# A chunk distance of 1,152 bytes in place of 1,056 for the normalised rows of a decoder step on one core

## The chip, the cores and the metric

The kernel runs on one core of a Trainium2 chip. The metric is the device time of one launch in microseconds (us). The kernel before took 1597.1 us in the median of three runs (1595.67, 1597.10 and 1597.43 us), a spread of 0.11%.

## The reference, cut to what matters

One inference step of a four-layer decoder: 256 prompt positions and 8 sample tokens go through the same weights, in float32. Every layer is `x += mixer(rmsnorm(x)); x += swiglu(rmsnorm(x))`, and a last rmsnorm closes the step. The mixer is a spatial gating MLP in layers 0 and 3, gated linear attention in layer 1, and block-sparse softmax attention in layer 2.

```python
def rms_norm(x, g):
    x32 = x.astype(jnp.float32)
    y = x32 * lax.rsqrt(jnp.mean(x32 * x32, axis=-1, keepdims=True) + EPS)
    return (y * g.astype(jnp.float32)).astype(x.dtype)

def swiglu(h, w_up, w_down):
    g, u = jnp.split(h @ w_up, 2, axis=-1)
    return (jax.nn.silu(g) * u) @ w_down

for i in range(DEPTH):          # D_MODEL = 1024, DEPTH = 4, D_FF = 2816
    hp, hs = rms_norm(xp, norm_mix[i]), rms_norm(xs, norm_mix[i])
    ...                         # mixer i % 3, with its projections w_in and w_out
    xp = xp + swiglu(rms_norm(xp, norm_ffn[i]), w_up[i], w_down[i])
    xs = xs + swiglu(rms_norm(xs, norm_ffn[i]), w_up[i], w_down[i])
```

What matters here are the products that start from a normalised row: `h @ w_in` in each mixer and `h @ w_up` in each swiglu, eight in all. The other large products (`w_out`, `w_down`) start from activations.

## The kernel before, in words

The activations lie transposed: a feature on each of 128 partitions, and along the partition the 264 tokens (256 + 8, `TOK`). 1,024 features are eight such chunks (`DC = 8`), so `x`, `xh` and `xl` are tiles of 128 x 8 x 264 numbers of 4 bytes. A chunk is 1,056 bytes long, and the next one begins right behind it.

Products are made to nearly float32 accuracy out of three products in the format fp32r. A number is split into a high and a low part. For the weights, ScalarE makes `whi` (line 464) and VectorE `wlo` (line 472) out of `raw`, which SyncE loads from HBM in pieces of 1 MB, two slots in turn. For the rows, ScalarE writes `xh`, the row times its gain, rounded (line 627), and VectorE writes `xl`, what rounding left (line 620). The division by the root mean square comes later, when a result leaves its bank.

`tile_mms` makes one output tile of 128 features by 264 tokens. For each chunk c of the contraction it issues three pairs of weight load and matmul: `whi` by `xh` (line 498), `whi` by `xl` (line 500), `wlo` by `xh` (line 502). The 128 x 128 piece of the weight is the stationary operand and the 264 columns of the row tile are the moving one. A tile with eight chunks is 24 pairs. The function has two kinds of callers. `pe_project` and its sisters in the mixers take `xh` and `xl`; `pe_out` takes `acth` and `actl`, tiles of 128 x 24 x 264 with the same chunk distance of 1,056 bytes, in pieces of eight chunks, the last one of six for `w_down` (22 chunks in all). Layer 1 has besides these a small product for its gate, eight chunks of three matmuls with only 16 weight columns (line 1398), which reads `xh` and `xl` too.

TensorE's order is written out by hand: tile after tile, each behind a wait for its piece of weights (`w_lo`) and for a free bank (`bank_read`). Between the layers' halves it waits for the new rows, chunk by chunk, on `xl_done`.

Where tiles lie in SBUF is fixed by `sb`, which hands out addresses one behind the other in the order of the calls, rounded up to 32 bytes. By its arithmetic `xh` begins at byte 74,240 of the partition, `xl` at 82,688, `acth` at 113,664 and `actl` at 139,008; all four are multiples of 128. Several short-lived tiles of layer 2 are laid over the bytes of `xh` and `xl` with `over`, at fixed distances from their start.

Of the kernel before, what the change touches and what calls it, by code (L numbers as in the profile page):

```python
# [26 lines left out]
F32R = mybir.dt.float32r  # L27
# [5 lines left out]
P = 128  # L33
D = 1024
DC = D // P
SEQ = 256
NSAMP = 8
TOK = SEQ + NSAMP
NBLK = SEQ // P
DEPTH = 4  # L40
EPS = 1e-6
# [112 lines left out]
def build(nc, A):  # L154

    ph = make_plan()
    with ExitStack() as ctx:
# [11 lines left out]
        def sb(name, shape, dt=F32):  # L169

            size = int(np.prod(shape[1:])) * 4
            start_of[name] = top[0]
            top[0] += -(-size // 32) * 32
            return nc.alloc_sbuf_tensor_at(name, shape, dt, offset=start_of[name])
# [7 lines left out]
        whi = sb("whi", [P, SLOTS, KC, PW], F32R)  # L182
        wlo = sb("wlo", [P, SLOTS, KC, PW], F32R)
        x = sb("x", [P, DC, TOK])
        xh = sb("xh", [P, DC, TOK], F32R)
        xl = sb("xl", [P, DC, TOK], F32R)
        tbuf = sb("tbuf", [P, BANKS, TOK])
        gbuf = sb("gbuf", [P, BANKS, TOK])
        gs = sb("gs", [P, 2, TOK])
        abuf = sb("abuf", [P, 2, TOK])  # L190
# [13 lines left out]
        lncols = sb("lncols", [P, 4 * HC])  # L204
        stats = sb("stats", [P, NBLK, 6, 6])
        moments = sb("moments", [P, NBLK, 2])
        lnstd = sb("lnstd", [P, NBLK])
        lninv = sb("lninv", [P, NBLK])
        lnshift = sb("lnshift", [P, NBLK])
        small = sb("small", [P, 16])  # L210
        eps = sb("eps", [P, 1])
        softs = sb("softs", [P, 2, 3, NBLK, 2])
        rinv_t = sb("rinv_t", [P, NBLK + 1])
# [2328 lines left out]
```

How the kernel before makes its waits and increments, by code:

```python
def need(eng, sem, value):  # L77
    if not isinstance(value, int) or value > 0:
        eng.wait_ge(sem, value)
# [41 lines left out]
    def wait(self, eng, name):  # L122
        eng.wait_ge(self.sem, self.number[name])
# [334 lines left out]
        def split_hi(act, landed, used, slot, half, k):  # L458
            act.wait_ge(raw_landed[slot], landed)
            need(act, mm_done, used)
            side = slice(half * P, half * P + P)
            act.activation(whi[:, slot, 0:k, side], raw[:, slot, 0:k, side], ACT.Copy)\
                .then_inc(w_hi, 1)
# [1 line left out]
        def split_lo(dve, number, slot, half, k):  # L467
            dve.wait_ge(w_hi, number)
            side = slice(half * P, half * P + P)
            dve.tensor_tensor(wlo[:, slot, 0:k, side], raw[:, slot, 0:k, side],
                              whi[:, slot, 0:k, side].bitcast(F32), ALU.subtract)\
                .then_inc(w_lo, 1)
# [34 lines left out]
        def sum_squares(pe, norm):  # L509
            if norm in SQUARED:
                pe.wait_ge(x_sq_done, DC * (SQUARED[norm] + 1))
                need(pe, rms_done, norm)
                squares = [x_sq[:, c, :] for c in range(DC)]
                if norm:
                    pe.wait_ge(sq_added, (ADDED - 1) * SQUARED[norm])
                    squares[0:ADDED] = [sqsum[:, :]]
                for c, square in enumerate(squares):
                    mm = pe.matmul(SS[:, 0:TOK], ones[:, 0:P], square, start=(c == 0),
# [8 lines left out]
        def turn_tile(pe, turn, func, j):  # L528
            pe.wait_ge(func_done, func + 1)
            need(pe, unturned, 2 * (turn - 1))
```

## Time and profile before

| | |
|---|---|
| median of three runs | 1597.1 us |
| profiled execution, first to last instruction (span) | 1601.2 us |
| its time around the span | the profile holds none |
| TensorE: busy, instructions | 1555.5 us (97%), 12,500 matmuls |
| weight loads | 1507.2 us (94%) |
| VectorE, ScalarE, GpSimd busy | 1050.0, 804.2, 106.4 us |
| mean granted TensorE clock | 0.986 of full speed |

A matmul's busy time runs from its start to its modelled end, and matmuls overlap: one of them is shown with about 284 ns, while the next one starts long before that. The distance from start to start is what tells the pace.

### The profile page before, as it was taken

How to read it: one execution, taken by the hardware profiler on the slowest of the kernel's cores; microseconds unless marked ns; L12 is line 12 of the kernel's file. 1: busy time of each engine (PE TensorE's matmuls, PEld its weight loads, DVE VectorE, ACT ScalarE, POOL GpSimd, SP SyncE). 2: the span in 40 equal slices, each digit the busy share in tenths (PEclk: the TensorE clock that was granted, in tenths of full speed). 3: DMA queues.
4: the chain of work that ended last, by engine and by line, in shares of the span. 5: the costliest groups of instructions: out<-in, count | busy, mean ns of one | idle time of the engine just before them, and what ended most of it. 6: DMA issues, size and time to landing. Idle time of an engine off the chain costs nothing.

```text
span 1601.2 us, 32321 instructions
## 1 busy us (share of the span) xinstructions
PE 1555.5 (97%) x12500; PEld 1507.2 (94%) x12500; DVE 1050.0 (66%) x1636; ACT 804.2 (50%) x1296; POOL 106.4 (7%) x137
## 2 busy tenths in 40 slices
PE   7999999999999999999999799999999999999998
PEld 5999999999998899999988579999999999999998
DVE  4578756666656567775558757666567786576654
ACT  4566545444453456564345546444355754454442
POOL 1000011000210000000220000000110000200000
PEclk9999999999998999999999899999999999999999
DMA  5444555555564348886667615555554445555553
GB/s 191 157 160 135 162 181 184 183 183 177 165 196 140 126 146 264 290 278 206 240 235 277 239 61 179 182 183 171 193 189 159 146 149 182 185 177 179 179 178 103
DMA packets 268085, 292.66 MB, mean 183 GB/s; under 512 B 6068, under 2 KB 260404, under 8 KB 267982
## 3 DMA queue, kind: packets, MB, share of 16 engines
q1 hardware_dynamic: 264860, 283.32, 53.5%
q0 software_dynamic: 2544, 7.83, 1.4%
q8 instruction: 72, 1.18, 0.3%
q14 instruction: 31, 0.25, 0.0%
q10 hardware_dynamic: 578, 0.08, 0.0%
HBM read 282.99 MB, written 8.22 MB: 182 GB/s over the span
## 4 chain that ended last, share of the span: by engine, by line
PE 89%; DVE 4%; ACT 3%; DMA 2%; issue 1%; SPq 0%; POOL 0%; DVEq 0%; POOLq 0%; ACTq 0%
PE banks L498 26%; PE banks L500 26%; PE banks L502 26%; ACT whi L464 2%; DVE wlo L472 1%; PE banks L965 1%; PE banks L2088 1%; PE banks L1449 1%; PE banks L956 1%; DMA raw<-in_w_in_c 1%; PE banks L519 1%; PE banks L2222 0%; DMA raw<-in_w_in_b 0%; PE banks L2259 0%; DMA raw<-in_w_in_a 0%
## 5 line engine op out<-in xcount | busy, mean ns | idle before, releaser
L464 ACT ACTIVATE whi<-raw 128x1024 fp32r<-128x1024 f32 (+1 forms) x480 | 500.7, 1044 | 628.3 <-PE banks L502 542.5
L472 DVE TENSOR_TENSOR wlo<-raw,whi 128x1024 fp32r<-128x1024 f32 (+1 forms) x480 | 580.7, 1211 | 340.6 <-ACT whi L464 340.2
L498 PE MATMUL banks<-xh,whi 128*128 128x264 f32 x2560 | 742.5, 290 | 5.2 <-DVE xl L620 4.4
L500 PE MATMUL banks<-xl,whi 128*128 128x264 f32 x2560 | 728.0, 284 | 0.0
L502 PE MATMUL banks<-xh,wlo 128*128 128x264 f32 x2560 | 727.4, 284 | 0.0
L498 PEld LDWEIGHTS banks<-xh,whi 128*128 128x128 f32 x2560 | 485.3, 190 | 9.3 <-DVE xl L620 5.3
L500 PEld LDWEIGHTS banks<-xl,whi 128*128 128x128 f32 x2560 | 485.6, 190 | 0.8 <-issue 0.5
L502 PEld LDWEIGHTS banks<-xh,wlo 128*128 128x128 f32 x2560 | 482.7, 189 | 0.0
L498 PE MATMUL banks<-acth,whi 128*128 128x264 f32 x1216 | 346.2, 285 | 1.5 <-DVE actl L1707 1.5
L500 PE MATMUL banks<-actl,whi 128*128 128x264 f32 x1216 | 345.4, 284 | 0.0
L502 PE MATMUL banks<-acth,wlo 128*128 128x264 f32 x1216 | 345.1, 284 | 0.0
L498 PEld LDWEIGHTS banks<-acth,whi 128*128 128x128 f32 x1216 | 229.9, 189 | 2.1 <-DVE actl L1707 1.9
L500 PEld LDWEIGHTS banks<-actl,whi 128*128 128x128 f32 x1216 | 229.7, 189 | 0.0
L502 PEld LDWEIGHTS banks<-acth,wlo 128*128 128x128 f32 x1216 | 228.7, 188 | 0.0
L705 POOL TENSOR_TENSOR sq<-x 128x264 f32 x40 | 26.1, 653 | 741.5 <-DVE x L612 741.0
L1141 DVE TENSOR_TENSOR tbuf<-banks,rinv 128x264 f32<-128x264 f32 x96 | 41.0, 427 | 30.1 <-PE banks L502 29.4
L627 ACT ACTIVATE xh<-x,cols 128x264 fp32r<-128x264 f32 x64 | 32.5, 510 | 55.6 <-DVE x L612 53.2
L620 DVE SCALAR_TENSOR_TENSOR xl<-x,cols,xh 128x264 fp32r<-128x264 f32 x64 | 42.9, 671 | 17.7 <-ACT xh L627 17.5
L758 DVE TENSOR_TENSOR tbuf<-banks,rinv 128x264 f32<-128x264 f32 x88 | 37.9, 431 | 24.9 <-PE banks L502 24.7
L771 DVE TENSOR_TENSOR abuf<-banks,gs 128x264 f32<-128x264 f32 x88 | 37.9, 430 | 22.2 <-PE banks L502 22.0
L708 POOL TENSOR_TENSOR sqsum<-sqsum,sq 128x264 f32<-128x264 f32 x40 | 46.6, 1166 | 3.1
L612 DVE TENSOR_TENSOR x<-x,banks 128x264 f32<-128x264 f32 x64 | 27.0, 422 | 18.4 <-PE banks L502 18.0
(325 smaller groups left out, 1080.0 us busy)
## 6 DMA issues: line engine op xcount, KB each, us to landing
raw<-in_w_up SPq DMA_DIRECT2D x88, 1024.0 KB, 4.9
raw<-in_w_in_a SPq DMA_DIRECT2D x48, 1024.0 KB, 5.0
raw<-in_w_down SPq DMA_DIRECT2D x32, 1024.0 KB, 5.0
raw<-in_w_out_a SPq DMA_DIRECT2D x24, 1024.0 KB, 5.0
raw<-in_w_down SPq DMA_DIRECT2D x16, 768.0 KB, 4.3
raw<-in_w_in_b SPq DMA_DIRECT2D x12, 1024.0 KB, 5.1
raw<-in_w_in_c SPq DMA_DIRECT2D x12, 1024.0 KB, 5.2
states<-in_state_gla SPq DMA_DIRECT2D x8, 512.0 KB, 6.2
```

What stands on the lines that cost most here:

```text
L464: act.activation(whi[:, slot, 0:k, side], raw[:, slot, 0:k, side], ACT.Copy)\
L472: dve.tensor_tensor(wlo[:, slot, 0:k, side], raw[:, slot, 0:k, side], whi[:, slot, 0:k, side].bitcast(F32), ALU.subtract)\
L498: pe.matmul(bank[:, 0:TOK], whi[:, slot, c, side], rh[:, c0 + c, :], start=(c0 + c == 0), stop=False)
L500: pe.matmul(bank[:, 0:TOK], whi[:, slot, c, side], rl[:, c0 + c, :], start=False, stop=False)
L502: mm = pe.matmul(bank[:, 0:TOK], wlo[:, slot, c, side], rh[:, c0 + c, :], start=False, stop=(c0 + c == depth - 1))
L612: dve.tensor_tensor(chunk(x, m), chunk(x, m), ps[j % BANKS][:, 0:TOK], ALU.add).then_inc(bank_read, 1)
L620: dve.scalar_tensor_tensor(out=xl[:, m, :], in0=x[:, m, :], scalar=cols[:, gain + m:gain + m + 1], in1=xh[:, m, :].bitcast(F32), op0=ALU.m ...
L627: act.activation(xh[:, m, :], x[:, m, :], ACT.Copy, scale=cols[:, gain + m:gain + m + 1])\
L708: pool.tensor_tensor(sqsum[:, :], sqsum[:, :], sq[:, :], ALU.add).then_inc(sq_done, 1)
L758: dve.tensor_tensor(tbuf[:, j, :], ps[j][:, 0:TOK], rinv[:, :], ALU.mult)\
L771: dve.tensor_tensor(abuf[:, j, :], ps[2 + j][:, 0:TOK], gs[:, j, :], ALU.mult)\
L1141: dve.tensor_tensor(tbuf[:, j, :], ps[j][:, 0:TOK], rinv[:, :], ALU.mult)\
```

## The change

The tiles `xh` and `xl` get rows of 288 numbers (1,152 bytes, nine times 128) in place of 264. The kernel goes on with views of their first 264 columns under the old names, so every use stays as it was written, and the last 24 numbers of each chunk are never written or read.

```diff
@@ -36,6 +36,7 @@
 SEQ = 256
 NSAMP = 8
 TOK = SEQ + NSAMP
+ROW = 288
 NBLK = SEQ // P
@@ -182,8 +183,9 @@
         x = sb("x", [P, DC, TOK])
-        xh = sb("xh", [P, DC, TOK], F32R)
-        xl = sb("xl", [P, DC, TOK], F32R)
+        xh_rows = sb("xh", [P, DC, ROW], F32R)
+        xl_rows = sb("xl", [P, DC, ROW], F32R)
+        xh, xl = xh_rows[:, :, 0:TOK], xl_rows[:, :, 0:TOK]
         tbuf = sb("tbuf", [P, BANKS, TOK])
         gbuf = sb("gbuf", [P, BANKS, TOK])
         gs = sb("gs", [P, 2, TOK])
```

No instruction is added, dropped or moved on any engine: what each engine executes reads the same before and after but for the line numbers. What differs are addresses. `xh` begins where it began. Its chunks 0 and 4 began at multiples of 128 bytes already (4 x 1,056 = 33 x 128); chunks 1 and 5 began 32 bytes behind one, 2 and 6 began 64 behind, 3 and 7 began 96 behind. `xl` begins 768 bytes later, and everything allocated after it 1,536 bytes later (twelve times 128). The top of the allocation goes from 226,560 to 228,096 bytes, under the limit of 229,344.

## Rows read from the trace of the kernel before

**Rows 1.** The page: TensorE's busy time, and the chain that ended last.
```profile
PE 1555.5 (97%) x12500; PEld 1507.2 (94%) x12500; DVE 1050.0 (66%) x1636; ACT 804.2 (50%) x1296; POOL 106.4 (7%) x137
...
PE 89%; DVE 4%; ACT 3%; DMA 2%; issue 1%; SPq 0%; POOL 0%; DVEq 0%; POOLq 0%; ACTq 0%
```
**Rows 2.** The page's costliest groups: busy us, mean ns, idle before and its releaser.
```profile
L498 PE MATMUL banks<-xh,whi 128*128 128x264 f32 x2560 | 742.5, 290 | 5.2 <-DVE xl L620 4.4
L500 PE MATMUL banks<-xl,whi 128*128 128x264 f32 x2560 | 728.0, 284 | 0.0
L502 PE MATMUL banks<-xh,wlo 128*128 128x264 f32 x2560 | 727.4, 284 | 0.0
```
**Rows 3.** Windows: length, busy of PE, PEld, DVE, ACT, POOL, granted clock, DMA.
```profile
672.96:699.06 26.10, 26.10 (x218) 26.10 (x217) 20.08 (x37) 15.11 (x26) 0.00 (x0) 1.00 0.83 274
803.43:806.22 2.79, 2.79 (x13) 2.69 (x12) 1.97 (x2) 1.73 (x3) 1.60 (x4) 0.50 0.67 228
```
**Rows 4.** TensorE's timeline, start and length in us: chunks 0 to 7, next tile.
```profile
672.96 0.28 PE L498 MATMUL banks<-xh,whi 128*128 128x264 f32 x1
...
673.32 0.28 PE L498 MATMUL banks<-xh,whi 128*128 128x264 f32 x1
...
673.68 0.29 PE L498 MATMUL banks<-xh,whi 128*128 128x264 f32 x1
...
674.05 0.28 PE L498 MATMUL banks<-xh,whi 128*128 128x264 f32 x1
...
674.40 0.28 PE L498 MATMUL banks<-xh,whi 128*128 128x264 f32 x1
...
674.76 0.28 PE L498 MATMUL banks<-xh,whi 128*128 128x264 f32 x1
...
675.13 0.28 PE L498 MATMUL banks<-xh,whi 128*128 128x264 f32 x1
...
675.49 0.29 PE L498 MATMUL banks<-xh,whi 128*128 128x264 f32 x1
...
675.86 0.28 PE L498 MATMUL banks<-xh,whi 128*128 128x264 f32 x1
...
699.06 0.28 PE L498 MATMUL banks<-xh,whi 128*128 128x264 f32 x1
```
**Rows 5.** The same view, gate product: chunks 0, 1, 4, 5, and what follows.
```profile
459.77 0.28 PE L1398 MATMUL banks<-xh,rank_hi 128*16 128x264 f32 x1
...
460.13 0.28 PE L1398 MATMUL banks<-xh,rank_hi 128*16 128x264 f32 x1
...
461.21 0.28 PE L1398 MATMUL banks<-xh,rank_hi 128*16 128x264 f32 x1
...
461.58 0.28 PE L1398 MATMUL banks<-xh,rank_hi 128*16 128x264 f32 x1
...
462.66 0.28 PE L498 MATMUL banks<-xh,whi 128*128 128x264 f32 x1
```
**Rows 6.** The same view, layer 1's down product: eight chunks, twice six, the next.
```profile
739.66 0.28 PE L498 MATMUL banks<-acth,whi 128*128 128x264 f32 x1
...
742.56 0.28 PE L498 MATMUL banks<-acth,whi 128*128 128x264 f32 x1
...
746.91 0.28 PE L498 MATMUL banks<-acth,whi 128*128 128x264 f32 x1
```
**Rows 7.** The same view, where the granted clock was 0.50.
```profile
804.46 0.42 PE L498 MATMUL banks<-xh,whi 128*128 128x264 f32 x1
804.68 0.42 PE L500 MATMUL banks<-xl,whi 128*128 128x264 f32 x1
```
**Rows 8.** The writers of the rows, by line: duration in ns min/median/max.
```profile
L627 ACT ACTIVATE xh<-x,cols x64: 497/515/520, 11.7 to 1400.5; 128x264 fp32r<-128x264 f32 x64
```
**Rows 9.** The same view, VectorE's part, and who waited for it (us, times).
```profile
L620 DVE SCALAR_TENSOR_TENSOR xl<-x,cols,xh x64: 478/522/1055, 12.3 to 1401.1; 128x264 fp32r<-128x264 f32 x64
...
  PEld banks L498: 5.3, 4
  PE banks L498: 4.4, 3
```

## The prediction

> **What bounds the kernel now.** I began with the page's busy times and its chain of waits [rows 1]. TensorE is busy for 97% of the span and holds 89% of the chain that ended last; no other engine has more than 4% of the chain. So the time is TensorE's stream of matmuls, and a change counts only if it alters the pace of that stream or a wait in it. The groups by line [rows 2] say how much of the stream reads the tiles of this change: 3 lines x 2,560 = 7,680 of the 12,500 matmuls have `xh` or `xl` as the moving operand, which is 320 tiles of 24 (and 24 more belong to the gate product of line 1398). Their idle time is 5.2 us before line 498 and nothing at the other two.
>
> The mean of 284 to 290 ns in those rows is not the pace, since matmuls overlap. The pace is read from the timeline, start to start. One tile's first matmul starts at 672.96 and the next tile's at 675.86; the ninth tile after it starts at 699.06 [rows 4]. That is 26.10 us for 9 x 24 = 216 matmuls, 120.8 ns each, at a granted clock of 1.00 and with TensorE busy for the whole window [rows 3]. A tile takes 2.90 us.
>
> **The change, part by part.** It adds, drops and moves no instruction. Three things differ: where chunks 1, 2, 3, 5, 6 and 7 of `xh` and `xl` begin when TensorE reads them, where the same chunks begin when ScalarE and VectorE write them, and the addresses of all tiles behind `xl`.
>
> First, the reads, the only large term. It is 320 tiles x 6 chunks x 3 = 5,760 matmuls whose moving operand now begins at a multiple of 128 bytes (for `xl`, too, counted from its new start). The trace of before shows such reads already, since chunks 0 and 4 of every tile begin at one. So I look at whether these two go faster than their neighbours in the same tile, behind the same weights and at the same clock. The starts of line 498 give, chunk by chunk from 0 to 7: 0.36, 0.36, 0.37, 0.35, 0.36, 0.37, 0.36 and 0.37 us for three matmuls each [rows 4]. Chunks 0 and 4 take 0.72 us together; a quarter of the tile is 2.90 / 4 = 0.725 us. The quickest chunk is number 3, which begins 96 bytes behind a multiple of 128. In the gate product, which reads the same two tiles at the same addresses, chunk 0 takes 460.13 - 459.77 = 0.36 us and chunk 4 takes 461.58 - 461.21 = 0.37 us, and all eight take 462.66 - 459.77 = 2.89 us, 0.361 each [rows 5]. In one place the aligned chunks are a hair quicker than the mean, in the other a hair slower, and both differences are no larger than the 0.01 us to which the rows are rounded. An effect of the start would have the same sign at both, so I read the small pattern as belonging to the place in the stream and not to the address.
>
> A third reading has another mix. A piece with six chunks of `acth` has chunks 0 to 5 of the pattern, two aligned of six in place of two of eight. The tile with eight chunks takes 742.56 - 739.66 = 2.90 us, that is 2.90 / 24 = 0.1208 us a matmul; two with six take 746.91 - 742.56 = 4.35 us, or 4.35 / 36 = 0.1208 us [rows 6]. With a larger share of aligned reads the pace is the same. There is also a reason in the arithmetic: a chunk of 1,056 bytes touches nine blocks of 128 bytes whether it begins at 0, 32, 64 or 96 behind a multiple (1,056, 1,088, 1,120 and 1,152 bytes end in the ninth block each time). If blocks of 128 bytes had a price, their number would not fall. The term is taken as 0 us. Its bounds from the rows are priced with the rivals: -6.4 us from rows 4 and +9.6 us from rows 5.
>
> The Trainium skill has a rule that speaks against the purpose of such padding: its page "SBUF — State Buffer", section "Door 1: The DMA port swizzle", gives SBUF lines of 16 bytes. All chunks began at multiples of 32 bytes before, so by that rule, too, nothing is gained. No run so far shows those 16 bytes.
>
> Second, the writers. `xh` is written 64 times in 497 to 520 ns [rows 8], `xl` 64 times in 478 to 1,055 ns [rows 9]. Take the whole spread of the first for an effect of the address: 23 ns x 64 = 1.5 us for `xh`. For `xl` I take the same 23 ns, since the long ones among them reach to twice the short and no alignment of one operand explains that; another 1.5 us. Both lie beside TensorE's tiles nearly always: what TensorE waits for on `xl` is 5.3 us in 4 waits of weight loads and 4.4 us in 3 waits of matmuls, two records of about the same waits [rows 9]. On the path there are then at most a few of the 128 instructions at 23 ns, about 0.1 us. I take 0, with bounds of -1.5 and +1.5 us.
>
> Third, the tiles behind `xl`. They move by 1,536 bytes, twelve times 128, so each keeps its place within 128 (and within 512) bytes. `acth` and `actl`, the other large moving operands, keep both distance and alignment. No row shows a price for such a move, and the tiles now at different addresses run at the same pace: 0.1208 us for `xh` and for `acth` [rows 4, 6]. I take 0, with +-0.5 us.
>
> The sum is 0 + 0 + 0 = 0 us. Made against the profiled execution, 1601.2 us stays 1601.2 us. That execution's span is 4.1 us longer than the median of the runs, 1597.1 us; the profile gives no time around the span. The difference belongs to both kernels alike, so the forecast for the runs is 1597.1 us. A measurement of this kernel can tell 0.2% (3.2 us) from no change.
>
> **Rivals.** Rival A, faster: aligned starts really are quicker by what rows 4 show. With eight aligned chunks a tile would take 4 x 0.72 = 2.88 in place of 2.90 us. 320 x 0.02 = 6.4 us less, 1590.7 us. For it: chunks 0 and 4 are not above the tile's mean there. Against it: chunk 3, and rows 5 with the other sign.
>
> Rival B, faster by far: misaligned starts are what keeps the stream from its full pace. At the granted clock of 0.50 (1.2 GHz) a matmul starts 0.22 us after the one before [rows 3, 7], for 264 columns one a cycle. Half of that is 0.110 us, and at the clock of 1.00 (2.4 GHz) the rows show 0.1208. If the padding took this away, 7,680 x 0.0108 = 83 us would go and the kernel would take 1514 us. Against it: chunks 0 and 4 would have to show 0.33 us already, and they show 0.36 and 0.36. The Trainium skill, "TensorE: Matmul & The Clock Gate", section "Back-to-back issue gap", has 264 / 2.4 + 2.5 = 112.5 ns for a matmul on its own at full clock; the trace does not agree, with 120.8 ns. By that page 8.3 ns of every matmul here are still to be explained, an estimated 64 us for 7,680 of them, or 1533 us if the padding took them all. The 16 weight columns of line 1398 run at the same pace as 128 [rows 5], so the weight load isn't the explanation.
>
> Rival C, slower: aligned starts are the bad ones. The weight chunks in `whi` and `wlo` lie 1,024 bytes apart and begin at a multiple of 128 every time. Were a weight load and the moving read disturbed by each other when both begin at the same place within 128 bytes, this would strike a quarter of the reads before and all of them after. The price is from rows 5, where the aligned chunks take 0.73 for two: eight take 2.92 in place of 2.89 us, 320 x 0.03 = 9.6 us more, 1606.7 us. It decides the result once an aligned matmul is slower than another by 3.2 / 5,760 = 0.6 ns. Against it: rows 4, where the aligned chunks are not above the mean, and rows 6, where the larger share of them changes nothing.
>
> Rival D: the change doesn't do what it says. The start of `xl` moves with it, and it is still a multiple of 128 (83,456 = 652 x 128), so it does. What is left of this case is a change of addresses that acts elsewhere, and by the third part it stays within 0.2%.
>
> **How the numbers follow.** No change (the forecast, D with it) gets 0.86, A 0.07, B 0.01 and C 0.06. So faster by over 0.2% is 0.08, within 0.2% is 0.86, slower by over 0.2% is 0.06. The range for 8 times in 10: the likeliest case fills it alone, and its own width is the spread of the runs, 1595.7 to 1597.4, with 1.5 + 1.5 + 0.5 = 3.5 us of the small bounds on either side, 1592.2 to 1600.9. I set 1593 to 1601.
>
> **What would show it.** In the profile after: nine tiles in a row in 26.10 us at a granted clock of 1.00, and line 498's starts 0.35 to 0.37 us apart for each chunk, in the same pattern with chunk 3 the quickest. That the pattern stays although all starts are now alike would prove it to be no matter of addresses. A tile of 2.88 us would be A, one of 2.64 us B, one of 2.92 us or more C. If the tiles keep 2.90 us and the time moves all the same, it must be in the waits between the halves of layers, in the writers (line 627's 497 to 520 ns should close up if the address matters to it) or in the stretches at half the clock, and my second or third part was wrong.

## The result, and the profile after

The changed kernel took 1601.89 us in the median of five runs (1599.32 to 1603.13), the kernel before 1597.1 us. The ratio is 1.0036 with a 95% interval of 1.0023 to 1.0048: slower by 0.36%, some 5.7 us (the medians themselves are 4.8 us apart). The forecast was 1597.1 us and no change, in a range of 1593 to 1601.

The runs of the changed kernel lie 2.1 us above their spans (1601.89 us and a span of 1599.8). By the same 2.1 us the profiled execution of before, span 1601.2, was an execution of about 1603 us, slower than every timed run of it. So the two spans can't be compared as they stand. The page of the changed kernel: busy time and chain, then the costliest groups.

```profile
PE 1555.4 (97%) x12500; PEld 1508.4 (94%) x12500; DVE 1050.7 (66%) x1636; ACT 804.0 (50%) x1296; POOL 105.1 (7%) x137
...
PE 90%; DVE 4%; ACT 3%; DMA 1%; issue 1%; SPq 0%; DVEq 0%; ACTq 0%
...
L500 PE MATMUL banks<-xh,whi 128*128 128x264 f32 x2560 | 744.5, 291 | 5.5 <-DVE xl L622 4.7
L502 PE MATMUL banks<-xl,whi 128*128 128x264 f32 x2560 | 729.9, 285 | 0.0
...
```

The chain has the shares of [rows 1] to within 1%, and the groups of [rows 2] stand as they did (lines are numbered 2 higher now), but each matmul on `xh` or `xl` is shown 1 ns longer. That small number is the trace of the result. TensorE's timeline of the changed kernel shows it plainly: the starts of the first six chunks of one tile, and of the tile nine further on (columns as in [rows 4]).

```profile
630.26 0.28 PE L500 MATMUL banks<-xh,whi 128*128 128x264 f32 x1
...
630.62 0.28 PE L500 MATMUL banks<-xh,whi 128*128 128x264 f32 x1
...
630.98 0.29 PE L500 MATMUL banks<-xh,whi 128*128 128x264 f32 x1
...
631.35 0.29 PE L500 MATMUL banks<-xh,whi 128*128 128x264 f32 x1
...
631.72 0.28 PE L500 MATMUL banks<-xh,whi 128*128 128x264 f32 x1
...
632.08 0.28 PE L500 MATMUL banks<-xh,whi 128*128 128x264 f32 x1
...
656.54 0.28 PE L500 MATMUL banks<-xh,whi 128*128 128x264 f32 x1
...
1342.15 0.28 PE L500 MATMUL banks<-acth,whi 128*128 128x264 f32 x1
...
1368.25 0.28 PE L500 MATMUL banks<-acth,whi 128*128 128x264 f32 x1
```

Nine tiles take 656.54 - 630.26 = 26.28 us in place of 26.10 [rows 3, 4]: 2.92 us a tile, not 2.90. The last two rows are tiles on `acth` and `actl`, which the change only moved by 1,536 bytes: 1368.25 - 1342.15 = 26.10 us for nine, as before. With 320 tiles on `xh` and `xl` the first is 320 x 0.02 = 6.4 us, against 5.7 us measured. (Compared one by one in the two traces, 287 tiles on `xh` and `xl` that ran at a granted clock of 1.00 in both take 5.1 us longer together, 17.8 ns each in the mean, and 148 on `acth` and `actl` 0.05 us longer. 320 x 0.0178 is 5.7 us.) Over the same stretch TensorE was busy throughout at a granted clock of 1.00, with the DMA share of before (window of the changed kernel):

```profile
630.26:656.54 26.28, 26.28 (x219) 26.28 (x217) 18.47 (x33) 15.15 (x25) 0.00 (x0) 1.00 0.83 273
```

Why the profiled execution of before was long nevertheless is in its clock. Its mean granted clock was 0.986, that of the changed kernel 0.990. From these an estimate is 2 x 0.014 x 1601.2 = 45 us at half clock against 32 us. In 13 us more at half clock, where a pair of load and matmul takes 0.220 us in place of 0.121, 13 x 0.45 = 5.8 us are lost, about what sets that execution above the runs. In the window 488 to 500 us, first of the kernel before, then of the changed one, the granted clock was 0.57 and 0.86:

```profile
488.00:500.00 12.00, 12.00 (x66) 10.54 (x65) 5.36 (x8) 0.47 (x2) 0.00 (x0) 0.57 0.38 130
```
```profile
488.00:500.00 12.00, 11.85 (x92) 10.76 (x92) 7.22 (x14) 2.03 (x3) 0.00 (x0) 0.86 0.42 141
```

In those 12 us the one execution did 66 matmuls and the other 92. Nothing ties these lengths to either kernel: in the eight runs of the kernel before that were made with e1, the mean granted clock went from 0.988 to 0.993.

The writers did not change: line 629 (627 before) takes 494 to 518 ns, line 622 (620 before) 479 to 1,054 ns, and what TensorE's weight loads wait for on `xl` is 5.7 us in place of 5.3 [rows 8, 9]:

```profile
L629 ACT ACTIVATE xh<-x,cols x64: 494/515/518, 11.7 to 1398.2; 128x264 fp32r<-128x264 f32 x64
...
L622 DVE SCALAR_TENSOR_TENSOR xl<-x,cols,xh x64: 479/520/1054, 12.3 to 1398.8; 128x264 fp32r<-128x264 f32 x64
...
```

### The profile page after: what moved, and what is told of

It reads as the page before. It is cut to its first block, busy times and chain, and to the rows that moved or that the text cites. A ratio compares the mean times of both kernels' runs of the same rounds, so it can differ in the third digit from the quotient of the medians.

```text
span 1599.8 us, 32321 instructions
## 1 busy us (share of the span) xinstructions
PE 1555.4 (97%) x12500; PEld 1508.4 (94%) x12500; DVE 1050.7 (66%) x1636; ACT 804.0 (50%) x1296; POOL 105.1 (7%) x137
## 4 chain that ended last, share of the span: by engine, by line
PE 90%; DVE 4%; ACT 3%; DMA 1%; issue 1%; SPq 0%; DVEq 0%; ACTq 0%
PE banks L500 27%; PE banks L502 27%; PE banks L504 27%; ACT whi L466 2%; PE banks L967 1%; DVE wlo L474 1%; PE banks L2090 1%; PE banks L1451 1%; PE banks L958 1%; DMA raw<-in_w_in_c 1%; PE banks L521 1%; PE banks L2224 0%; DVE xl L622 0%; PE banks L2261 0%; DMA raw<-in_w_in_a 0%
## 5 line engine op out<-in xcount | busy, mean ns | idle before, releaser
L801 ACT ACTIVATE gbuf<-tbuf 128x264 f32<-128x264 f32 x88 | 36.1, 410 | 4.8 <-DVE tbuf L760 4.0
```

The lines of the kernel that those rows point to most:

```text
L801: act.activation(gbuf[:, j, :], tbuf[:, j, :], ACT.Silu).then_inc(func_done, 1)
```

## The experiments

The pace is read as above: nine tiles on `xh` and `xl` in a row, at a granted clock of 1.00, somewhere behind 630 us, and nine tiles on `acth` behind 1,340 us. Three theories stood at the start. **S**: the start of a moving chunk within 64 bytes sets its price. **M**: equal chunks of `xh` and `xl` get in each other's way when they lie a multiple of 1,024 bytes apart. **W**: the weight load and the moving read of the same time disturb each other, by where both stand. Each edit is against the changed kernel unless it says otherwise.

### e1: all starts 32 bytes behind a multiple of 128

```diff
+        top[0] += 32
         xh_rows = sb("xh", [P, DC, ROW], F32R)
         xl_rows = sb("xl", [P, DC, ROW], F32R)
+        top[0] += 96
```

> Chunk distance 1,152 bytes as in the changed kernel, but xh and xl both begin 32 bytes behind a multiple of 128 (and what follows keeps its place within 128). Every chunk then begins 32 bytes behind a multiple of 64. Theory S (the start within 64 bytes sets the pace: a read that begins at a multiple of 64 costs 1.67 ns more than the mean and one that begins 32 behind 0.83 to 1.67 ns less): a tile on xh and xl takes 2.88 us, 9 tiles 25.92 us, and the kernel about 1591 us. Theory M (xh and xl chunks at the same place within 1,024 bytes get in each other's way): 2.92 us, 9 tiles 26.28, about 1602 us. Theory W (a chunk distance of a multiple of 128 gets in the way of the weight load, whatever the start): 2.92 us a tile.

```profile
630.85 0.29 PE L502 MATMUL banks<-xh,whi 128*128 128x264 f32 x1
...
657.25 0.29 PE L502 MATMUL banks<-xh,whi 128*128 128x264 f32 x1
```

Nine tiles in 26.40 us, 2.933 each, and 1606.62 us a run, a ratio of 1.0064 (1.0044 to 1.0085) to the kernel before. Theory S, which wanted 2.88, falls. So does the idea that an aligned start is the bad one: this layout has none and is the slowest of all. Theories M and W both wanted 2.92 and are too low by 0.013 us.

### e2 and e3: the distance between xh and xl

e2 moves `xl` by 256 bytes in the changed kernel:

```diff
         xh_rows = sb("xh", [P, DC, ROW], F32R)
+        top[0] += 256
         xl_rows = sb("xl", [P, DC, ROW], F32R)
```

> The changed kernel with xl 256 bytes further, so that chunk c of xh and of xl no longer lie a multiple of 1,024 bytes apart (9,216 before this edit, 9,472 now); all starts stay multiples of 128. Theory S: 2.92 us a tile, 9 tiles 26.28 us. Theory M: back to 2.90 us, 9 tiles 26.10. Theory W: 2.92 us.

e3 moves it by 768 bytes in the kernel before:

```diff
         xh = sb("xh", [P, DC, TOK], F32R)
+        top[0] += 768
         xl = sb("xl", [P, DC, TOK], F32R)
```

> The kernel before (chunk distance 1,056 bytes) with xl 768 bytes further, so that chunk c of xl lies 9,216 = 9 x 1,024 bytes behind chunk c of xh, as in the changed kernel. Theory S: 2.90 us a tile, 9 tiles 26.10. Theory M: 2.92 us, 9 tiles 26.28. Theory W: 2.90 us.

First e2, then e3:

```profile
632.37 0.28 PE L501 MATMUL banks<-xh,whi 128*128 128x264 f32 x1
...
658.65 0.28 PE L501 MATMUL banks<-xh,whi 128*128 128x264 f32 x1
```
```profile
632.43 0.28 PE L499 MATMUL banks<-xh,whi 128*128 128x264 f32 x1
...
658.53 0.28 PE L499 MATMUL banks<-xh,whi 128*128 128x264 f32 x1
```

26.28 us with the distance broken and 26.10 us with it made: theory M falls both ways. One run each took 1604.15 and 1595.74 us, beside 1595.64 for the kernel before on the same chip. e3 also clears the 768 bytes by which the change moves `xl`.

### e4: only xh padded

```diff
-        xl_rows = sb("xl", [P, DC, ROW], F32R)
-        xh, xl = xh_rows[:, :, 0:TOK], xl_rows[:, :, 0:TOK]
+        xl = sb("xl", [P, DC, TOK], F32R)
+        xh = xh_rows[:, :, 0:TOK]
```

> Only xh has the distance of 1,152 bytes; xl has 1,056. Two of three matmuls read xh. Theory S: the price of 20 ns a tile goes by reads, two thirds of it: 2.913 us a tile, 9 tiles 26.22 us. Theory M (only chunk 0 of the two coincides within 1,024 bytes): 2.90 to 2.903 us, 9 tiles 26.10 to 26.12. Theory W: two thirds of the reads keep step with the weights, 26.22 us.

```profile
630.64 0.29 PE L500 MATMUL banks<-xh,whi 128*128 128x264 f32 x1
...
656.98 0.29 PE L500 MATMUL banks<-xh,whi 128*128 128x264 f32 x1
```

26.34 us, 2.927 a tile, and 1603.69 us in one run. Half of the change costs more than the whole: 27 ns a tile in place of 20. No theory wanted that. It rules out any account in which a read has a price by where it starts, by one rule for both tiles, and the prices add up: such an account has to put the price of `xh` alone at two thirds of the whole. (That padding `xl` would by itself make a tile 7 ns quicker is not excluded by this run; `xl` alone was never padded.)

### e5: TensorE alone

The decoder is left out, and with it every product of the reference; nothing runs but TensorE. Each set is 96 pairs, four tiles in the order of `tile_mms`, from a source line of its own, at the addresses given:

```python
    ...
    add("as_before")                              # xh 74240, xl 82688, 1,056 apart; whi 33024, wlo 49408, 1,024 apart
    add("as_after", xl=83456, d=1152)
    add("as_start32", xh=74272, xl=83488, d=1152)
    add("as_xh_only", xl=83456, d=1152, dl=1056)
    add("w16_before", wc=16)                      # 16 weight columns
    add("w16_after", xl=83456, d=1152, wc=16)
    add("w64_before", wc=64)
    add("w64_after", xl=83456, d=1152, wc=64)
    for s in (0, 32, 64, 96, 16, 4):
        add(f"fix_s{s}", xh=74240 + s, xl=74240 + s, d=0)
    ...
```

> No part of the decoder: TensorE alone, with every other engine idle, runs 37 sets of 96 pairs of weight load and fp32r matmul, each set from one source line, at the addresses of the four layouts run so far and at others (a fixed moving chunk at several starts; weight chunks of 16 or 64 columns; other chunk distances; 128 to 512 moving columns). Theory W (the weight load and the moving read of the same time disturb each other in SBUF, by where both stand): the real layouts keep their paces of 120.8, 121.7, 122.2 and 122.0 ns with nothing else running, and with 16 weight columns the difference between the layouts of before and after is gone, as in the gate product (2.889 and 2.884 us for 24). Theory O (the other engines' reads and writes in SBUF disturb the moving read): alone, all layouts run at one pace, near half of the 220 ns of half clock plus some 2 ns, 112 ns. Theory A (start of the moving chunk within 128 bytes alone): the sets with one fixed chunk at starts 0, 32, 64 and 96 differ among themselves, whether the weights move or stand still.

The chain of waits of this kernel has a row for each set: start and length in us, line, pairs. Lines 189 to 196 are the first eight sets of the list, lines 197 and 198 the fixed chunk at 0 and at 32.

```profile
37.64 11.60 PE banks L189 x96
49.24 11.67 PE banks L190 x96
60.91 11.73 PE banks L191 x96
72.64 11.71 PE banks L192 x96
84.35 11.55 PE banks L193 x96
95.90 11.62 PE banks L194 x96
107.52 11.57 PE banks L195 x96
119.10 11.53 PE banks L196 x96
130.63 11.53 PE banks L197 x96
142.15 11.72 PE banks L198 x96
```

Divided by 96 the first four are 120.8, 121.6, 122.2 and 122.0 ns, to 0.1 ns the paces of the kernels before and after, of e1 and of e4 (2.90, 2.92, 2.933 and 2.927 us by 24). The whole difference is there with ScalarE, VectorE and GpSimd idle and a DMA share of 0.00 from 40 to 400 us: theory O falls, and the cause is inside TensorE's own two reads. The last two rows show one moving chunk read over and over, 120.1 ns at a multiple of 128 and 122.1 ns 32 bytes behind it. On that the start matters, as theory A had said, with the aligned one among the quick ones, against what the change as a whole did. But it is no rule that aligned is best. 16 bytes behind a multiple of 128 the fixed chunk is as quick (120.1 ns, line 201), and with the weight chunk standing still too, starts at 0, 32, 64 and 96 gave 121.3, 122.1, 121.0 and 121.6 ns (lines 203 to 206), the third the quickest; the first of these ran at 120.1 ns when e6 had it again. With 64 weight columns the order of before and after turns round (11.57 and 11.53 us); with 16 it stays (11.55 and 11.62), where theory W had wanted the difference gone. So the size of the weight load takes part, but a short load does not take the effect away.

### e6 and e7: moving the weights, on TensorE alone

Same kernel, other sets. e6 moves the weight tiles, `xl` or both; e7 repeats the layouts of before and after with the weights 0 to 112 bytes further, each twice in two orders.

> As the run before (no part of the decoder, TensorE alone), 76 sets of 96 pairs: the layout of before, of after and others with the weight tiles, xl, or both moved by 4 to 512 bytes, and other distances between weight chunks. Theory W (weight load and moving read disturb each other by where both stand): moving only the weights by 16 to 96 bytes changes the pace of the layouts of before (120.83 ns) and after (121.64), in both directions, within the band of 120.0 to 122.2 ns seen so far, and some feasible layout reaches 120.0. Theory A' (only the moving starts matter, in some joint pattern): sets that differ in the weights alone run at one pace.

> No part of the decoder: TensorE alone, 77 sets of 96 pairs. The layouts of before and after with the weight tiles moved by 0 to 112 bytes, each twice and the second time in another order. Theory W with a pace fixed by the addresses: each layout has the same pace both times (120.83 for before, 121.64 for after, 120.07 for after with the weights 16 bytes further), and moving weights and rows together by the same bytes leaves the pace. Theory H (the addresses leave several lasting rhythms, and what ran before picks one): some layouts run at two paces, as after with the weights 32 bytes further did (121.22 in one run, 123.21 in the next).

From e6, the layout of after with the weights 16 and 32 bytes further (lines 257, 258):

```profile
679.86 11.56 PE banks L257 x96
691.42 11.83 PE banks L258 x96
```

From e7: before and after unmoved (181, 182), after with the weights 8 (186), 16 (190), 32 (198) and 64 (202) bytes further; before with the weights 32 bytes further (197); after with weights and rows both 64 bytes further (214); and after unmoved once more, later and in the other order (246).

```profile
37.40 11.60 PE banks L181 x96
49.00 11.67 PE banks L182 x96
...
95.76 11.55 PE banks L186 x96
...
142.32 11.73 PE banks L190 x96
...
224.45 11.61 PE banks L197 x96
236.06 11.84 PE banks L198 x96
...
282.87 11.63 PE banks L202 x96
...
422.63 11.67 PE banks L214 x96
...
796.25 11.67 PE banks L246 x96
```

With the moving rows untouched, moving the weights alone takes 96 pairs from 11.55 to 11.84 us, 120.4 to 123.3 ns each. Theory A' falls and W's core stands: the pace belongs to the two addresses together. What counts seems to be how far the one lies from the other: with weights and rows moved together by 32 or 64 bytes, before and after kept their paces (120.9 to 121.0 and 121.6 ns), though not by 16 bytes (121.8 and 121.3 for before, 120.6 for after). The two layouts are not equally sensitive either. That of before stayed between 120.8 and 121.0 ns with the weights 8, 32, 64 or 96 bytes further, where that of after ran from 120.4 to 123.4. The starts of before step through 0, 32, 64 and 96 anyway, so that a shift by 32 deals out the same four distances in another order; that this is the reason was not tested.

Within a kernel each layout kept its pace the second time to 0.3 ns a matmul in all cases but one (0.5 ns). But after with the weights 16 bytes further ran at 11.56 us in e6 and 11.73 in e7 (and in e5 the layout with 32 bytes ran at 11.63, against 11.83 in e6 on the same chip and 11.84 in e7). Some layouts have more than one lasting rhythm, so theory H has a part too. Moving the weights by 128 bytes left both layouts at their paces (120.9 and 121.7 ns), by 256 that of before, the only one that was tried with it. The layout with 16 bytes, for which the kernel had been expected to take some 1590 us, was never run in the kernel; what it would do there is not shown.

### e8: the weights 64 bytes further, in the real kernel

```diff
+        top[0] += 64
         whi = sb("whi", [P, SLOTS, KC, PW], F32R)
         wlo = sb("wlo", [P, SLOTS, KC, PW], F32R)
+        top[0] += 64
```

> The changed kernel with whi and wlo 64 bytes further and nothing else changed within 128 bytes: xh, xl, acth and actl are where they were. Theory W: a tile on xh and xl takes 2.906 us (121.10 ns a matmul, as the bare set with this layout), 9 tiles 26.16 us, a tile on acth and actl stays at 2.90, and the kernel loses 4.5 us against the changed one, 1597 to 1598 us. A cause in the moving rows alone: 2.92 us a tile, about 1602 us.

```profile
631.41 0.28 PE L502 MATMUL banks<-xh,whi 128*128 128x264 f32 x1
...
657.57 0.28 PE L502 MATMUL banks<-xh,whi 128*128 128x264 f32 x1
```

26.16 us for nine tiles, 2.907 each, as the bare set said to 1 ns; tiles on `acth` stayed at 2.90. A cause in the moving rows alone would have left 2.92. Two thirds of the price is gone by an edit that never touches `xh` or `xl`. The time is less clear than the pace: 1600.62 us in the median of ten runs (1596.66 to 1602.18), a ratio of 1.0025 (1.0014 to 1.0037) to the 1595.88 us of before on that chip. The expectation of 1597 to 1598 us was missed, and the ratio stands for 4.0 us. 320 x 0.007 = 2.2 us of them are in the tiles on `xh` and `xl`. More than half of the rest is on record as clock: these ten runs had a mean granted clock of 0.9892, the thirteen of before 0.9903, and among those thirteen 0.001 of clock goes with 1.0 us. What is left, under 1 us, is less than the ratio is known to. The profiled execution, at a clock of 0.991, was the quickest of the ten, 1596.66 us. Whether the edit has to do with the lower clock of the others is not shown.

### e9: the weights 8 bytes further, an attempt to beat both

```diff
-        whi = sb("whi", [P, SLOTS, KC, PW], F32R)
-        wlo = sb("wlo", [P, SLOTS, KC, PW], F32R)
+        whi_room = sb("whi", [P, SLOTS * KC * PW + 32], F32R)
+        whi = whi_room[:, 2:SLOTS * KC * PW + 2].rearrange("p (s k w) -> p s k w", s=SLOTS, k=KC)
+        ...     # wlo the same way
```

> The changed kernel with whi and wlo 8 bytes further (both get 128 bytes more room, so what follows keeps its place within 128). Theory W: a tile on xh and xl takes 2.889 us (120.4 ns a matmul, as both bare sets with this layout), 9 tiles 26.00 us, one on acth and actl stays at 2.90; 320 x 0.031 = 10 us less than the changed kernel, 1592 us, which is under the kernel before (by 3.5 us). A cause in the moving rows alone: 2.92 us a tile and about 1602 us.

The bare sets had 120.4 ns for this layout, and 1592 us were expected. Nine tiles on `xh` in layer 1, nine in layer 3, nine on `acth` in layer 3:

```profile
631.51 0.28 PE L502 MATMUL banks<-xh,whi 128*128 128x264 f32 x1
...
657.72 0.28 PE L502 MATMUL banks<-xh,whi 128*128 128x264 f32 x1
...
1430.40 0.28 PE L502 MATMUL banks<-xh,whi 128*128 128x264 f32 x1
...
1456.32 0.28 PE L502 MATMUL banks<-xh,whi 128*128 128x264 f32 x1
...
1342.67 0.28 PE L502 MATMUL banks<-acth,whi 128*128 128x264 f32 x1
...
1369.01 0.28 PE L502 MATMUL banks<-acth,whi 128*128 128x264 f32 x1
```

The same layout runs at 26.21 us in layer 1 and at 25.92 us in layer 3, 2.912 and 2.88 a tile, and the tiles on `acth` rose to 26.34 us, 2.927, where the bare set had kept 2.90. This is theory H inside the kernel: one set of addresses, two rhythms, and TensorE stays in the one into which it fell. The run took 1599.34 us, 1.0014 (1.0005 to 1.0023) of before: quicker than the changed kernel, not quicker than the one before. The tiles of the one execution traced say why. Beside those of before, at a granted clock of 1.00 in both, 288 tiles on `xh` take 0.5 us less together, so that the change's price is gone, and 148 on `acth` take 3.8 us more. The sum of 3.2 us is inside the interval (0.8 to 3.7 us) and above its middle, 2.2 us; which rhythms the other executions had is not known.

### e10: other distances, on TensorE alone

```python
    for wd in (1024, 1032):                       # distance of the weight chunks
        for w in (0, 8, 64):                      # place of the weights
            for d in (1056, 1064, 1072, 1088, 1120, 1152, 1160, 1184, 1216):
                for t in (0, 64):                 # place of xl
                    ...
```

> No part of the decoder: TensorE alone, 109 sets of 96 pairs: chunk distances of 1,056 to 1,216 bytes, xl at a multiple of 128 or 64 behind one, weights at 0, 8 or 64 bytes and 1,024 or 1,032 bytes apart. Theory W: all paces lie within 120.0 and 123.3 ns, no distance is best for all places of the weights, and the layouts of before and after with weights at 0 show 120.83 and 121.64 again. If the chunk distance by itself set the pace, one distance would be best in every row.

Lines 178 and 188 are the layouts of before and after, and 206 is after with the weights 8 bytes further:

```profile
38.37 11.60 PE banks L178 x96
...
155.10 11.68 PE banks L188 x96
...
365.38 11.56 PE banks L206 x96
```

No distance is best throughout. With the weights unmoved and `xl` at a multiple of 128 the pace falls off steadily with the padding as long as the distance is a multiple of 32: 120.8, 121.1, 121.4, 121.7, 122.0 and 122.0 ns for 1,056, 1,088, 1,120, 1,152, 1,184 and 1,216 bytes (1,064, 1,072 and 1,160 fall out of the row, with 121.7, 121.5 and 122.4). With the weights 8 bytes further 1,152 is the best of all nine. Of 108 layouts only three ran clearly under the 120.83 ns of before. The best, at 120.4, is that of e9, and the kernel did not keep its pace; the second, at 120.6 (1,184 bytes, `xl` 64 behind a multiple of 128, weights unmoved), and the third, at 120.7, were not tried in the kernel. One of all sets came out above the expected band, at 123.7 ns. The layout of before is near the best end of what these addresses give, and no version that beats it was found.

## Why the prediction was wrong, step by step

**What bounds the kernel**: right. The time moved with the pace of the matmul stream and with nothing else. The waits and writers are the same.

**First, the reads**: this step failed. It took the term as 0 us, and the runs show +20 ns a tile in the steady stretches, 6.4 us by 320 tiles and 5.7 us measured. Three inferences in it were wrong.

The first: chunks 0 and 4 are aligned already, so they show today what all chunks will cost. They don't, because a start-to-start interval inside a steady stream isn't the price of one operand. e4 shows it: with one price for an aligned read, `xh` padded alone would have cost less than both, and a tile costs more (2.927 against 2.92). That the rhythm runs over several matmuls, and a chunk put among others has the rhythm of the mix, is the reading that fits; no run takes it apart. The sign that changed between [rows 4] and [rows 5] was taken for proof that addresses don't matter; it only said that single intervals don't carry the answer. After the change the chunks of a tile start 0.36, 0.36, 0.37, 0.37 and 0.36 us apart: the dip at chunk 3, which the text had said would stay, is gone.

The second: the gate product has 16 weight columns and the same pace as 128, so the weight load isn't involved. e7 and e8 show that it is. Moving only the weights moves the pace by up to 3.0 ns a matmul on TensorE alone, and it took back 13 of the 20 ns a tile in the kernel. A smaller load is another load, not an absent one. The changed kernel shows it by itself: its gate product reads the padded rows behind other weights, and there the padding cost nothing, 463.10 - 460.22 = 2.88 us for 24 matmuls in place of 2.89 [rows 5].

```profile
460.22 0.28 PE L1400 MATMUL banks<-xh,rank_hi 128*16 128x264 f32 x1
...
463.10 0.28 PE L500 MATMUL banks<-xh,whi 128*128 128x264 f32 x1
```

The third: pieces with six chunks run at the same pace as those with eight, so the share of aligned reads doesn't matter. True of that layout, where all starts follow the same ladder of 32 bytes; it says nothing of a layout with another ladder.

**Second and third part**: right. The writers show 494 to 518 ns against 497 to 520, and the tiles on `acth`, moved by 1,536 bytes, kept 2.90 us. e2 and e3 show the same for `xl` moved by 256 and 768 bytes. The prediction also said that the 4.1 us between the profiled execution and the runs belong to both kernels alike. They don't, they are that execution's clock, but the forecast did not rest on it.

**The rivals.** C was the one that came nearest. It named a tile of 2.92 us, which is what the changed kernel has, and the weight load and the moving read as the two that disturb each other, which e5 to e8 bear out. Its time was too high, 1606.7 against 1601.9, because it was counted from the 2.89 us of [rows 5] and not from the 2.90 of the tiles: 0.03 in place of 0.02 us. Its reason, that weights and rows do worst when both begin at the same place within 128 bytes, is wrong: e1 has no such start and is slower still, and in e7 the layout of after does worse with its weights 32 bytes away (123.4 ns) than at the same place (121.6). It had a chance of 0.06, far too little for a mechanism that the trace of before can't exclude: the rows there hold only one ladder of addresses. A fell with its sign. B fell in so far as no layout came under 120.0 ns; its observation stands, since even the best one is 10 ns above half of the 220 ns that all eight kernels traced show at half clock. The 112.5 ns to which it was also compared are, as it says, for a matmul on its own, and no run here has one. D, a change that acts elsewhere, was not what happened.

**The range** was made of the spread of the runs and of bounds for the small terms, and left both bounds of the large term outside. With rival C's 9.6 us in it, it would have held 1601.9.

What stays open is what in SBUF or in TensorE makes the two reads disturb each other, why the rhythm repeats for moves of 128 bytes, and what picks one of two rhythms where a layout has both. That the pair of addresses sets the pace, or in e9 the two paces that it leaves, is shown; how it does is not.

## What to carry to other kernels

Where TensorE is the bound and runs fp32r pairs of load and matmul, the place of the moving tile and of the weights in the partition can matter: here it was worth up to 3% on TensorE alone (120.0 to 123.7 ns) and 1.8% between tiles of the real kernels (2.88 to 2.933 us). Rounding a row up to a round number of bytes can as well cost as gain. It can't be read off the intervals of single matmuls in another layout; it can be measured in one run by TensorE alone, some 100 layouts at 12 us each, and such bare paces, read behind the first tile of a set, carried over to the kernel within 1 ns a tile in five layouts of six. Check the steady stretches of the real kernel all the same, since a layout may have two rhythms, and give a change that alters every address of the bounding stream a range as wide as that.

## What the runs showed of the hardware

- Pace of a pair of load (128 columns) and fp32r matmul (264 columns) at the granted clock of 1.00: 120.0 to 123.7 ns by addresses alone, with all other engines idle. At 0.50 it was 220 ns in all eight kernels traced, whatever the addresses.
- With one moving chunk at a multiple of 128 bytes, alone on TensorE: 111.1 ns for 128 columns, 120.5 for 256, 131.7 for 288 and 226.8 for 512.
- Weights moved by 8, 32, 64, 96, 128 or 256 bytes leave the pace of the layout of before (120.8 to 121.0 over 96 pairs); by 4 bytes it is 122.3. The layout of after kept its own with 128 bytes (121.7), and ran from 120.4 to 123.4 with 8 to 32.
- The same addresses held 2.88 us a tile in one layer and 2.91 in another of the same execution (e9).
